# Key and value chunks moved forward in the weight stream of a streaming-encoder layer

## The diff under test

The nine key and value chunks move forward in the stream. Between neighbours there were 3 query chunks throughout; now there are 1, 2, 3, 3, 3, 3, 4 and 4. Loads come in pairs from chunk 4 on, not from chunk 2. TensorE's program follows the stream, and its small products move with it: the first value chunk now stands ahead of the sum for `cq`, and the second directly behind the indexer's products, ahead of the wait for `idx_read`. ScalarE and VectorE take splits, scalings, sums and rotations in the matching order.

```diff
@@ -70,9 +70,9 @@
     def some(name, first, end):
         return [(name, c) for c in range(first, end)]
 
-    early = [("kv", 0, 1), ("iq", 0, 3), ("kv", 1, 2), ("iq", 3, 6), ("kv", 2, 3), ("iq", 6, 8), ("aq", 0, 1), ("kv", 3, 4),
-             ("aq", 1, 4), ("kv", 4, 5), ("aq", 4, 7), ("kv", 5, 6), ("aq", 7, 8), ("cq", 0, 2), ("kv", 6, 7), ("cq", 2, 4),
-             ("ag", 0, 1), ("kv", 7, 8), ("ag", 1, 4), ("kv", 8, 9), ("ag", 4, 8)]
+    early = [("kv", 0, 1), ("iq", 0, 1), ("kv", 1, 2), ("iq", 1, 3), ("kv", 2, 3), ("iq", 3, 6), ("kv", 3, 4), ("iq", 6, 8),
+             ("aq", 0, 1), ("kv", 4, 5), ("aq", 1, 4), ("kv", 5, 6), ("aq", 4, 7), ("kv", 6, 7), ("aq", 7, 8), ("cq", 0, 3),
+             ("kv", 7, 8), ("cq", 3, 4), ("ag", 0, 3), ("kv", 8, 9), ("ag", 3, 8)]
     late = [("bg", 0, 8), ("uq", 0, 3), ("mg0", 0, 8), ("uk", 0, 2), ("mg1", 0, 8), ("mg2", 0, 4), ("uv", 0, 2), ("mg2", 4, 8),
             ("mg3", 0, 8), ("wo", 0, 16), ("wout", 0, KD - 1), ("wlast", 0, 4)]
     return [chunk for part in early + late for chunk in some(*part)]
@@ -100,7 +100,7 @@
 
     made, i = [], 0
     while i < len(ORDER):
-        n = 2 if 2 <= i < NUMBER["wout", 8] and i % RING % 2 == 0 and i % RING < RING - 1 else 1
+        n = 2 if 4 <= i < NUMBER["wout", 8] and i % RING % 2 == 0 and i % RING < RING - 1 else 1
         made.append((i, n))
         i += n
     return made
@@ -390,33 +390,34 @@
             pe.wait_ge(own_scaled, 1)
             main("iq", 0, 1)
             pe.wait_ge(ones_set, 1)
+            pe.wait_ge(all_summed, 1)
+            nc.tensor.matmul(ps[:, 5, 0:NTOK], ones[:], x_all[:, 0, :], start=True, stop=True).then_inc(all_sum_ready, 1)
+            kv(KV_AK)
+            main("iq", 1, 3)
+            kv(KV_AK + 1)
+            main("iq", 3, 4)
             pe.wait_ge(own_summed, 1)
             nc.tensor.matmul(ps[:, 4, 0:1], rot[:, 0, :], ones[:, 0:1], start=True, stop=True).then_inc(own_sum_ready, 1)
-            main("iq", 1, 2)
-            pe.wait_ge(all_summed, 1)
-            nc.tensor.matmul(ps[:, 5, 0:NTOK], ones[:], x_all[:, 0, :], start=True, stop=True).then_inc(all_sum_ready, 1)
-            main("iq", 2, 3)
-            kv(KV_AK)
-            main("iq", 3, 6)
-            kv(KV_AK + 1)
+            main("iq", 4, 6)
+            kv(KV_CKV)
             main("iq", 6, 8)
             main("aq", 0, 1)
-            kv(KV_CKV)
+            kv(KV_CKV + 1)
             main("aq", 1, 2)
             pe.wait_ge(c_landed, 32)
             pe.wait_ge(iq_roped, 1)
             transposes(6, [iq_z[:].rearrange("p h n -> p (h n)")[:, P * j:P * j + P] for j in range(4)])\
                 .then_inc(iqt_ready, 1)
             main("aq", 2, 4)
-            kv(KV_CKV + 1)
+            kv(KV_CKV + 2)
             main("aq", 4, 7)
-            kv(KV_CKV + 2)
+            kv(KV_CKV + 3)
             main("aq", 7, 8)
-            main("cq", 0, 2)
+            main("cq", 0, 3)
             pe.wait_ge(aq_roped, 1)
             transposes(7, [aq_z[:, j, :] for j in range(4)]).then_inc(aqt_ready, 1)
-            kv(KV_CKV + 3)
-            main("cq", 2, 4)
+            kv(KV_AV)
+            main("cq", 3, 4)
             main("ag", 0, 1)
 
             pe.wait_ge(root_done, 2)
@@ -427,11 +428,11 @@
             nc.tensor.matmul(ps[:, 5, 0:IDX_HEADS], c64[:, C_SPREAD:C_SPREAD + P], iw, start=True, stop=True)
             nc.tensor.matmul(ps[0:SLOTS, 5, IDX_HEADS:2 * IDX_HEADS], c64[:, C_SPREAD_I:C_SPREAD_I + SLOTS], iw,
                              start=True, stop=True).then_inc(iw_spread, 1)
-            kv(KV_AV)
+            main("ag", 1, 2)
             pe.wait_ge(iqt_copied, 1)
             pe.wait_ge(cq_normed, 1)
             transposes(6, [cq_n[:, 0:P], cq_n[:, P:2 * P]]).then_inc(cqt_ready, 1)
-            main("ag", 1, 2)
+            main("ag", 2, 3)
 
             pe.wait_ge(small_roped, 1)
             pe.wait_ge(past_doubled, 1)
@@ -449,14 +450,14 @@
                 last = nc.tensor.matmul(ps[32 * par:32 * par + 32, 6 + par, 0:SKEYS],
                                         iq_s[r].rearrange("p j h t -> p (j h t)"), ik2[r, 0:SKEYS], start=True, stop=True)
             last.then_inc(idx_ready, 1)
-            main("ag", 2, 4)
+            kv(KV_AV + 1)
+            main("ag", 3, 4)
 
             pe.wait_ge(idx_read, 6)
             for u in range(4):
                 nc.tensor.matmul(ps[0:32, 4, 0:SEQ], made[:, M_GATHER:M_GATHER + 32], rel[:, u, :], start=u == 0, stop=u == 3)
             nc.tensor.matmul(ps[32:64, 4, 0:SKEYS], c64[:, C_GATHER_S:C_GATHER_S + 32], rel_s[:], start=True, stop=True)\
                 .then_inc(score_ready, 1)
-            kv(KV_AV + 1)
 
             pe.wait_ge(lat_summed, 1)
             nc.tensor.matmul(ps[:, 7, 0:NTOK], ones[:], lat_sq[:, 0, :], start=True, stop=True).then_inc(lat_sum_ready, 1)
@@ -727,8 +728,8 @@
                 act.wait_ge(var_done, count)
                 nc.scalar.activation(out, var, ACT.Sqrt).then_inc(root_done, 1)
 
-            root(own_root, own_var, 1)
-            root(r_all[:, 1, :], r_all[:, 0, :], 2)
+            split_weights(KV_AK)
+            root(r_all[:, 1, :], r_all[:, 0, :], 1)
 
             act.dma_start(v_tok[:, 0:2, :], d["cache_a_v"].rearrange("(k p) n -> p k n", p=P)).then_inc(v_past_landed, 16)
             act.dma_start(ckv_tok[:, 0:2, :], d["cache_mla_ckv"].rearrange("(k p) n -> p k n", p=P))\
@@ -754,18 +755,19 @@
                 return t[:].rearrange("p j h t -> p (j h t)")
 
             every = slice(0, P)
+            split_weights(KV_AK + 1)
+            root(own_root, own_var, 2)
+            split_weights(KV_CKV)
+            split_weights(KV_CKV + 1)
             act.wait_ge(own_rstd, 1)
-            split_weights(KV_AK)
-            split_weights(KV_AK + 1)
-            split_weights(KV_CKV)
             scaled("iq", iq_z[:].rearrange("p h n -> p (h n)"), every, slice(0, 512)).then_inc(group_read, 1)
-            split_weights(KV_CKV + 1)
             act.wait_ge(iqt_ready, 1)
             by_head = ps[:, 6, :].rearrange("p (j h t) -> p j h t", j=4, h=2)
             nc.scalar.copy(iq_p[:].rearrange("p h j t -> p j h t"), by_head[:, :, :, 0:OWN_P])
             nc.scalar.copy(iq_s[:], by_head[:, :, :, OWN_SAMPLE]).then_inc(iqt_copied, 1)
             split_weights(KV_CKV + 2)
             split_weights(KV_CKV + 3)
+            split_weights(KV_AV)
             scaled("aq", aq_z[:].rearrange("p h n -> p (h n)"), every, slice(0, 512)).then_inc(group_read, 1)
             act.wait_ge(aqt_ready, 1)
             act.wait_ge(pads_cleared, 2)
@@ -773,7 +775,6 @@
             nc.scalar.copy(aq_p[:], by_head[:, :, :, 0:OWN_P])
             nc.scalar.copy(aq_s[:, :, 0:16].rearrange("p g (j t) -> p g j t", j=4), by_head[:, :, :, OWN_SAMPLE])\
                 .then_inc(aqt_copied, 1)
-            split_weights(KV_AV)
             scaled("cq", cq_z[0:64, :], slice(0, 64), slice(0, 272))
             scaled("cq", cq_z[64:P, 0:256], slice(64, P), slice(0, 256)).then_inc(group_read, 1)
             act.wait_ge(group_read, 3)
@@ -947,22 +948,14 @@
             dve.wait_ge(own_cleared, 2)
             nc.vector.tensor_tensor(x_own[:, :, 0:OWN], x_raw[:], norm_g[:].rearrange("p (k o) -> p k o", o=1).broadcast_to(
                 [P, KD, OWN]), ALU.mult).then_inc(own_scaled, 1)
-            dve.wait_ge(own_squared, 1)
-            for half in range(2):
-                last = nc.vector.tensor_reduce(own_sq[:, half, 0:OWN], sq_first.rearrange("p (k t) -> p t k", k=KD), AX_X,
-                                               ALU.add)
-            last.then_inc(own_summed, 1)
-            dve.wait_ge(all_squared, 4)
-            for n in (8, 4, 2, 1):
-                last = nc.vector.tensor_tensor(x_all[:, 0:n, :], x_all[:, 0:n, :], x_all[:, n:2 * n, :], ALU.add)
-                if n > 1:
-                    settled(last)
-            last.then_inc(all_summed, 1)
-            dve.wait_ge(own_sum_ready, 1)
-            rstd(own_r, own_var, own_root, ps[:, 4, 0:1], D_MODEL, 1)
-            nc.vector.tensor_scalar(own_half, own_r, 0.5, None, ALU.mult).then_inc(own_rstd, 1)
+            for i in range(1, 4):
+                dve.wait_ge(all_squared, i + 1)
+                settled(nc.vector.tensor_tensor(x_all[:, 0:4, :], x_all[:, 0:4, :], x_all[:, 4 * i:4 * i + 4, :], ALU.add))
+            settled(nc.vector.tensor_tensor(x_all[:, 0:2, :], x_all[:, 0:2, :], x_all[:, 2:4, :], ALU.add))
+            nc.vector.tensor_tensor(x_all[:, 0, :], x_all[:, 0, :], x_all[:, 1, :], ALU.add).then_inc(all_summed, 1)
+            split_weights(KV_AK)
             dve.wait_ge(all_sum_ready, 1)
-            rstd(r_all[:, 2, :], r_all[:, 0, :], r_all[:, 1, :], ps[:, 5, 0:NTOK], D_MODEL, 2)
+            rstd(r_all[:, 2, :], r_all[:, 0, :], r_all[:, 1, :], ps[:, 5, 0:NTOK], D_MODEL, 1)
 
             def rotate_own(z, dims, kind, heads, done):
 
@@ -981,11 +974,9 @@
```

(26 more changed lines are left out.)

## What the kernel has to compute

```python
def layer(h, qpos, past, norm_g, w_in, w_uq, ...):
    xn = rmsnorm(h, norm_g)
    aq, ak, av, agate, iq, ik, iw, cq, ckv, kr, bgate, mg = split_proj(xn @ w_in)
    ...   # rotary on aq, ak, iq, ik, kr; cq and ckv normalised
    o_a = dsa_attend(aq, keys_a, values_a, iq, idx_keys, iw, qpos, kpos)   # indexer scores, top-k, attention
    y_a = (o_a * jax.nn.silu(agate)) @ w_o_a
    o_b = mla_attend(q_nope, q_rope, ckv, krope, w_uk, w_uv, qpos, kpos)
    y_b = (o_b * jax.nn.silu(bgate)) @ w_o_b
    g = jax.nn.sigmoid(mg)
    m = g[..., :D_MODEL] * y_a + g[..., D_MODEL:] * y_b
    return h + m @ w_out, (ak, av, ik, ckv, kr)
# behind it: y = rmsnorm(h, final_g)
```

## Where the time went without the edit

| what | value |
|---|---|
| time, median of two runs | 397.83 us (392.39 and 403.27) |
| the profiled execution's own time | 393.3 us |
| its span on the slowest core | 391.5 us (cores 387.0 to 391.5) |
| busy share PE / DVE / ACT | 81% / 29% / 18% |
| moved by DMA, mean rate | 126.88 MB, 324 GB/s |
| chain that ended last, by engine | DMA 44%, PE 42%, DVE 8% |
| mean granted TensorE clock, that core | 0.962 |

### One profiled run, no edit

One profiled execution on the slowest core, in us unless ns is written; L12 is line 12 of the kernel. 1 busy time (PEld: TensorE's weight loads), 2 busy tenths in 40 slices (PEclk: granted clock), 3 DMA queues, 4 the chain that ended last, 5 costly groups with the idle time before them and its releaser, 6 DMA issues.

```text
span 391.5 us, 4167 instructions; the slowest of 8 cores (387.0 to 391.5 us)
## 1 busy us (share of the span) xinstructions
PE 317.4 (81%) x1742; PEld 165.9 (42%) x1742; DVE 113.1 (29%) x315; ACT 68.7 (18%) x148; POOL 4.0 (1%) x15
## 2 busy tenths in 40 slices
PE   0746999998799999999787999999658668686564
PEld 0721777557688382433222553753212122242222
DVE  1965825303331688002210111139200010100002
ACT  3932202202322304122112102001020000000002
POOL 1000000000000000002000000000000000000000
PEclk9987999999999999999998999999998899899998
DMA  7999999999999959999999999999999999999991
GB/s 224 300 342 346 321 343 324 352 339 336 341 343 334 342 184 322 327 335 353 336 343 347 344 348 333 352 343 345 343 331 325 350 347 344 338 336 341 336 332 39
DMA packets 13291, 126.88 MB, mean 324 GB/s; under 512 B 1884, under 2 KB 2974, under 8 KB 4568
## 3 DMA queue, kind: packets, MB, share of 16 engines
q1 hardware_dynamic: 12384, 125.49, 93.6%
q10 hardware_dynamic: 888, 1.12, 1.3%
HBM read 126.14 MB, written 0.46 MB: 323 GB/s over the span
## 4 chain that ended last, share of the span: by engine, by line
DMA 44%; PE 42%; DVE 8%; SPq 2%; ACT 1%; issue 1%; ACTq 0%; DVEq 0%
DMA ring<-in_w_rows 44%; PE ps L354 18%; PE ps L374 4%; PE ps L375 3%; PE ps L376 3%; PE ps L660 2%; PE ps L384 2%; DVE w_lo L934 1%; DVE work L1107 1%; DVE stat L1106 1%; PE ps L682 1%; PE ps L588 1%; PE ps L608 1%; PE ps L502 1%; PE ps L625 1%; PE ps L614 1%
## 5 line engine op out<-in xcount | busy, mean ns | idle before, releaser
L354 PE MATMUL ps<-ring,x_own 128*64 128x512 f32 (+1 forms) x576 | 132.1, 597 | 15.6 <-DMA ring<-in_w_rows 15.4
L354 PEld LDWEIGHTS ps<-ring,x_own 128*64 128x64 f32 x576 | 39.3, 141 | 84.6 <-issue 64.2
L374 PE MATMUL ps<-x_hi,w_hi 128*128 128x288 f32 x144 | 45.3, 314 | 18.3 <-DVE x_lo L942 12.3
L376 PE MATMUL ps<-x_hi,w_lo 128*128 128x288 f32 x144 | 44.1, 307 | 0.0
L375 PE MATMUL ps<-x_lo,w_hi 128*128 128x288 f32 x144 | 44.1, 307 | 0.0
L682 PE MATMUL ps<-ring,m_t 128*64 128x512 f32 (+1 forms) x180 | 29.1, 467 | 12.6 <-DMA ring<-in_w_rows 12.6
L374 PEld LDWEIGHTS ps<-x_hi,w_hi 128*128 128x128 f32 x144 | 28.8, 200 | 22.9 <-issue 18.8
L709 ACT CAST w_hi<-ring 128x512 fp32r<-128x512 f32 x36 | 19.6, 617 | 67.2 <-DMA ring<-in_w_rows 59.7
L934 DVE TENSOR_TENSOR w_lo<-ring,w_hi 128x512 fp32r<-128x512 f32 x36 | 22.5, 687 | 25.2 <-ACT w_hi L709 25.2
L375 PEld LDWEIGHTS ps<-x_lo,w_hi 128*128 128x128 f32 x144 | 29.0, 201 | 0.0
L376 PEld LDWEIGHTS ps<-x_hi,w_lo 128*128 128x128 f32 x144 | 28.6, 199 | 0.0
(11 more groups left out here) (278 smaller groups left out, 256.4 us busy)
## 6 DMA issues: line engine op xcount, KB each, us to landing
ring<-in_w_rows SPq DMA_DIRECT2D x47, 2048.0 KB, 20.8
ring<-in_w_rows SPq DMA_DIRECT2D x21, 1024.0 KB, 22.8
x_all<-in_x_all SPq DMA_DIRECT2D x4, 576.0 KB, 10.1
ring<-in_w_rows SPq DMA_DIRECT2D x4, 256.0 KB, 20.1
ckv_tok<-in_cache_mla_ckv ACTq DMA_DIRECT2D x1, 512.0 KB, 28.9
x_raw<-in_x_own SPq DMA_DIRECT2D x1, 288.0 KB, 12.6
ak_t<-in_cache_a_k SPq DMA_DIRECT2D x1, 256.0 KB, 16.9
v_tok<-in_cache_a_v ACTq DMA_DIRECT2D x1, 256.0 KB, 14.8
```

What stands on the lines that cost most here:

```text
L354: last = nc.tensor.matmul(ps[64 * half:64 * half + 64, n % 2, 0:cols.stop - cols.start], x_own[:, k, :], w[:, i, cols], start=k == 0, stop ...
L374: nc.tensor.matmul(out, w_hi[:, k, :], x_hi[:, k, :], start=k == 0, stop=False)
L376: last = nc.tensor.matmul(out, lo[:, k, :], x_hi[:, k, :], start=False, stop=k == KD - 1)
```

## Measured

The edit saved 0.85% of the run time.

| | before | after |
|---|---|---|
| median of the runs, us | 393.78 (18 runs) | 390.48 (20 runs) |
| ratio to before, 95% interval | 1 | 0.9915 [0.9894, 0.9936] |
| span on the slowest core of the profiled run, us | 391.5 | 389.0 |
| mean rate over the span, GB/s | 324 | 326 |
| chain that ended last: DMA, PE, DVE | 44%, 42%, 8% | 39%, 51%, 5% |

A part of the runs of both kernels has one die at a lower clock and takes about 400 us; the ratio leaves these out. The 18 runs of before include the two shown ahead. The kernel became 0.85% faster, 0.0085 x 393.78 = 3.3 us.

What follows compares the result with a forecast made beforehand. The prediction took the weight stream (DMA) to bound the stage: 392.4 us, the lower of two times before, less 4.4 us for the large dip gave 388.0, and some tenths given back at the gate's wait made 388.5 us; range 384 to 395.

Steps and rivals of the forecast that it cites:

- The stream bounds this stage, and only a dry ring can be won back: Whole stage: DMA engines as good as always busy with weights, so reordering gains only where the ring has run dry.
- the two dips: Core 0's rate falls from 140.25 to 148.75 us, losing 4.4 us, and at 152.95 us, losing at most 1.5 us.
- The large dip: From 140.25 to 148.75 us: 166 GB/s against 342 GB/s later, losing 4.4 us; it should go.
- Some tenths are given back at the wait for the gate: At TensorE's wait for VectorE's gate: some tenths of a us lost, taking 388.0 us to 388.5 us.
- The small second dip: At 152.95 us: 281 GB/s against 342 GB/s, losing at most 1.5 us; half should stay.
- The query chunks start about one pass, 6.6 us, earlier: Query chunks behind the scores, before at 145.54 us, should start about 6.6 us earlier.
- TensorE waits several microseconds for VectorE's gate, at about 156.8 us: VectorE's search and gate hold TensorE until about 156.80 us; slots freed before should just carry the stream over it.
- The strongest way to be slower: Chain from cq's sum to the indexer's weights, behind one 1.8 us query chunk, delays the search: 401 us; slower chance 0.06.
- Earlier splits and passes at the start cost nothing while the stream is full: At the kernel's start: taking splits and passes earlier costs nothing while the stream is full.

Runs made afterwards that it cites:

- The exchange by itself: Kernel before, with only the last value pass moved from behind the gathering of the scores to ahead of the wait for idx_read; ratio 1.006 [1.0039, 1.0081].
- The new stream without the exchange: Kernel after, with the last value chunk one query chunk further back and its pass behind the gathering again; second time, ratio 0.9956 [0.9916, 0.9997].
- the early half of the change alone: Key and value chunks 0 to 3 placed as after, with single loads; from the last latent chunk on as before; ratio to before 1.0039 [1.0020, 1.0058].
- the late half with the exchange: Key and value chunks 0 to 3 and loads as before; from the last latent chunk on as after; ratio to before 0.9956 [0.9940, 0.9973].

## Looking back

### Why the prediction was right in its result and where its steps missed

The measured outcome, 0.85% or 3.3 us faster, has this main cause: the weight stream no longer runs dry between 140 and 150 us. Over the eight cores the rate there rose from 237 to 346 GB/s, because TensorE freed the ring's slots again 4.5 us earlier (the later `ag` chunks came up at 139.2 in place of 143.7 us). It did so because its waits ahead of them, 4.0 us between 60 and 146 us in the mean of the cores, went. That this lateness sets the time was shown by the old kernel with nothing changed but a last value pass of one product in place of three: no dip, ratio 0.994 [0.991, 0.997].

*The stream bounds this stage, and only a dry ring can be won back.* Right. From 20 to 140 us the rate is 340 GB/s in both kernels, and the gain is no larger than the two dips together, 3.2 us and 15 x (344 - 311)/344 = 1.4 us. The Trainium skill's "HBM Reference", section "Specifications (TRN2)", gives about 358 GB/s as one core's share when both cores of a memory domain stream; the 340 to 345 GB/s of these traces lie near it.

*The large dip loses 4.4 us, and it goes.* It went, but the term was mis-sized. It was read from core 0, the core with the deepest dip (188 GB/s from 140 to 150 us; others had up to 301). The mean of the eight gives 10 x (346 - 237)/344 = 3.2 us. Core 0 itself became 5.2 us shorter (386.3 in place of 391.5 us), but then core 4 was the longest, with 389.0 us.

*Some tenths are given back at the wait for the gate.* The place was right, the size too small: the wait became 7.1 us long, and from 165 to 240 us the rate is 338 in place of 344 GB/s, 75 x 6/344 = 1.3 us. The small second dip, of which half was to stay, gave 15 x (326 - 311)/344 = 0.7 us; the forecast's sum left out the other half, 0.75 us. Together 3.2 + 0.7 - 1.3 = 2.6 us, as much as the bytes moved by 240 us give (0.88 MB at 344 GB/s) and as the two profiled executions differ (393.3 and 390.8 us). That all runs give 3.3 us was not traced further. The forecast gain was 3.9 us; the forecast time, 388.5 us, lies 2 us below the measured median also because it started from one run of 392.39 us, near the fastest (392.13 us) of the 18 of the kernel before.

*The query chunks start about one pass, 6.6 us, earlier, as passes are taken earlier and the last one is put under VectorE's reading.* This step missed. It was 4.5 us in the mean, and not for the pass's length: the same passes still stand ahead of these chunks. That core 0 came out at 6.5 us was luck. It is the waits that went, 4.0 us in the mean and on core 0 from 5.6 us to 0.3 us between 60 and 146 us. The prediction named only one of them, that for VectorE's reading of the indexer's products (0.6 us). The others went because TensorE has passes to make there whose chunks land sooner: on core 0 the split of the third latent chunk began at 78.6 us in place of 88.4 us, that of the last one at 88.5 us in place of 101.0 us. With the early chunks alone moved and the last latent chunk at its old place, its split began at 101.4 us (core 7; 100.9 us before) and the dip stayed. Neither the exchange nor the new stream brings the gain alone. The exchange by itself made the kernel slower, ratio 1.006 [1.004, 1.008]: search and gate came 5.6 us later in the mean and the stream ran at 329 GB/s behind them. The new stream without the exchange kept a part of the gain, 0.9956 [0.9916, 0.9997]: TensorE waited 2.4 us for VectorE and then, on core 0, ran 7 us at a granted clock of 0.57. Together, the time won by the earlier chunks pays for most of the delay that the exchange gives the search: gathering and gate came 1.9 us later than before, not 5.6 us.

*TensorE waits several microseconds for VectorE's gate, at about 156.8 us.* Right: 7.1 us on every core, until 156.64 us on core 0 and 157.8 us in the mean, and the stream lost 1.3 us over it.

*The strongest way to be slower: the chain from the sum for `cq` to the indexer's weights, no longer covered by a pass.* It did not come. Behind the one query chunk TensorE's next transposes, of `cq_n`, start with no wait on any core (122.65 us on core 0). The gathering starts at 135.00 us on core 0, 135.14 us before; its 1.9 us in the mean come with the pass that now stands ahead of it.

*Earlier splits and passes at the start cost nothing while the stream is full.* Not borne out by itself: with the early half of the change alone the kernel took 1.5 us more, 0.4 us of it in bytes moved by 240 us.

How the gain splits over the early and the late half is known only in part: the late half with the exchange gave 0.9956 [0.9940, 0.9973], the early half alone 1.0039 [1.0020, 1.0058], both together 0.9915. Why the early half alone costs as much as it does was not found.

### What to carry to other kernels

In a kernel bound by one stream through a ring, look for the stretch in which the stream runs dry, and then, ahead of it, for the waits that made the consumer late; here a reordering won no more than the dips, averaged over the cores and not read from one. An exchange that fills a wait on one engine can delay the other engine's chain by what it fills it with, so test it alone: here it filled a wait of 0.6 us with a pass of 6.6 us, lost 0.6%, and paid only together with chunks that arrived sooner.

### What the runs showed of the hardware

A bare wait of TensorE can cost more than its length. Behind the 2.4 us wait in the kernel with the new stream but without the exchange, the 7 us that followed had on core 0 a granted clock of 0.57, a mean between the levels of 1.2 GHz (0.5) and 2.4 GHz (1), and the first eight products took 2.74 us in place of 1.91 us; behind the 5.1 us wait with the early half of the change alone it was 0.70 over 10 us (core 7); behind the 7.1 us wait for the gate, two query chunks took 5.40 us in place of 3.65 us. Not every wait of this size did so: in the kernel before, on core 0, the clock stayed at 1.00 from 90 to 100 us behind a wait of 2.8 us, and was 0.76 from 105 to 112 us behind one of 2.2 us. The Trainium skill's "TensorE: Matmul & The Clock Gate", section "HAM oscillation — how this bites in real kernels", describes the same: a wait for data lets the clock fall, and the next work starts cold; these traces agree, but for waits like that of 2.8 us.

The same program's dip differed from core to core, from 188 to 301 GB/s between 140 and 150 us before the change, although all eight run the same instructions.
